# Gate and up weights of each expert in two halves of the contraction, with a semaphore for each half

**Trace summary.** One profiled execution on the slowest core, in us unless ns is written; L12 is line 12 of the kernel. 1 busy time (PEld: TensorE's weight loads), 2 busy tenths in 40 slices (PEclk: granted clock), 3 DMA queues, 4 the chain that ended last, 5 costly groups with the idle time before them and its releaser, 6 DMA issues.

```text
span 1121.6 us, 12724 instructions
## 1 busy us (share of the span) xinstructions
PE 1012.5 (90%) x4414; PEld 506.8 (45%) x4415; DVE 471.5 (42%) x1141; ACT 227.6 (20%) x416; POOL 232.2 (21%) x133
## 2 busy tenths in 40 slices
PE   4798867999899997999989999999999699979983
PEld 2344535777545453444444444444444244434431
DVE  0347857777347663233223333333233133313225
ACT  2124435555500201111111111111111011101101
POOL 1036667000000001122112212222122112112210
PEclk9899888999999998999999999999999899989998
DMA  9914434700300358998999999999999899989433
GB/s 370 398 69 155 161 134 171 327 2 2 120 19 19 145 204 350 328 323 304 359 384 373 334 399 314 403 377 380 384 376 368 323 379 383 349 315 367 145 102 153
DMA packets 55910, 296.37 MB, mean 264 GB/s; under 512 B 12066, under 2 KB 12322, under 8 KB 28834
## 3 DMA queue, kind: packets, MB, share of 16 engines
q1 hardware_dynamic: 31940, 199.02, 44.4%
q10 hardware_dynamic: 8928, 62.92, 13.9%
q0 software_dynamic: 14976, 33.59, 12.0%
HBM read 280.79 MB, written 35.65 MB: 282 GB/s over the span
## 4 chain that ended last, share of the span: by engine, by line
PE 68%; DMA 18%; DVE 8%; ACT 2%; issue 2%; another core or an unknown queue 1%; SPq 0%; ACTq 0%; POOLq 0%; DVEq 0%
PE psum L1094 18%; PE psum L1235 10%; PE psum L1100 7%; PE psum L1070 5%; PE psum L1253 4%; DMA ring<-in_w_up_dram 4%; DMA xres<-in_w_up_dram 4%; PE psum L999 4%; PE psum L1211 3%; PE psum L1011 3%; PE psum L960 3%; PE psum L1023 3%; DVE stat L1388 3%; DMA xm<-h_rows,gidx 3%; DMA cm<-h_rows,gidx 2%
## 5 line engine op out<-in xcount | busy, mean ns | idle before, releaser
L1094 PE MATMUL psum<-ring,lnr 128*128 128x512 f32 x352 | 155.8, 595 | 1.3 <-ACT lnr L832 1.0
L615 POOL DMA_INDIRECT acc_rows<-xm,sidx x52 | 83.0, 1596 | 265.1 <-DVE sidx L1711 231.1
L1235 PE MATMUL psum<-ring,lnr 128*64 128x512 f32 x384 | 132.4, 609 | 3.4 <-DMA xres<-in_w_up_dram 3.4
L1699 DVE SCALAR_TENSOR_TENSOR pmix<-psum,iw,pmix 128x256 f32<-128x256 f32 x52 | 25.1, 484 | 260.5 <-ACT pmix L849 260.5
L1719 DVE TENSOR_TENSOR xm<-psum,joint 128x1024 f32<-128x1024 f32 x52 | 63.7, 1224 | 99.1 <-PE psum L1100 65.3
L832 ACT ACTIVATE lnr<-psum 128x512 f32<-128x512 f32 x104 | 56.4, 595 | 232.9 <-PE psum L1211 221.2
L1094 PEld LDWEIGHTS psum<-ring,lnr 128*128 128x128 f32 x352 | 65.6, 192 | 75.9 <-issue 74.8
L568 POOL TENSOR_TENSOR joint<-ring,joint 128x4096 f32<-128x4096 f32 x8 | 73.0, 9119 | 105.1 <-ACT ring L709 105.1
L849 ACT ACTIVATE pmix<-psum 128x256 f32<-128x256 f32 x52 | 20.0, 384 | 345.7 <-PE psum L1094 209.8
L1100 PE MATMUL psum<-kq,vr 128*128 128x512 f32 x160 | 73.4, 602 | 0.0
L1235 PE MATMUL psum<-joint,lnr 128*64 128x512 f32 x112 | 54.5, 643 | 17.8 <-DMA ring<-in_w_up_dram 17.8
(11 more groups left out here) (252 smaller groups left out, 1443.0 us busy)
## 6 DMA issues: line engine op xcount, KB each, us to landing
ring<-in_w_gate_dram SPq DMA_DIRECT2D x43, 1024.0 KB, 13.6
ring<-in_w_up_dram SPq DMA_DIRECT2D x43, 1024.0 KB, 25.2
kq<-in_w_down_dram ACTq DMA_DIRECT2D x28, 1024.0 KB, 11.1
ring<-in_w_down_dram ACTq DMA_DIRECT2D x20, 1024.0 KB, 11.2
ring<-in_w_mod_dram SPq DMA_DIRECT2D x8, 2048.0 KB, 7.2
joint<-in_w_gate_dram SPq DMA_DIRECT2D x11, 1024.0 KB, 9.3
joint<-in_w_up_dram SPq DMA_DIRECT2D x11, 1024.0 KB, 23.8
xres<-in_w_gate_dram SPq DMA_DIRECT2D x10, 1024.0 KB, 14.1
```

Source lines behind the costliest of these rows:

```text
L615: nc.gpsimd.indirect_dma_start(out=acc_rows[0:rows, :], out_offset=bass.IndirectOffsetOnAxis(ap=sidx[:, i % 2:i % 2 + 1], axis=0), in_=ysb ...
L1094: last = mm(PS[bank].rearrange("p (u f) -> p u f", u=2), lhs(c), w[:, :, c, :], start=(c == 0), stop=(c == DC - 1))
L1235: last = mm(PS[i % 2][r, :].rearrange("p (u f) -> p u f", u=2), x[:, P * c + HALF * h:P * c + HALF * h + HALF], w[h][:, :, c, :], start=(c ...
```

**Old kernel.**

| | us |
|---|---|
| median of 3 runs | 1125.66 |
| lowest and highest | 1124.87, 1129.53 |
| the profiled execution's own time | 1123.69 |
| its span in the profile | 1121.6 |
| TensorE matmul busy in the span | 1012.5 (90%) |
| VectorE busy | 471.5 (42%) |
| GpSimd busy | 232.2 (21%) |
| ScalarE busy | 227.6 (20%) |
| granted TensorE clock, mean | 0.967 of full |

**Computes.**

```python
def moe_ffn(h, w_router, router_bias, w_gate, w_up, w_down, ws_gate, ws_up, ws_down):
    ...   # sigmoid scores, the best 4 of 8 groups, the best 8 of 64 experts, weights wr
    def expert_block(out, blk):
        tok, wr, e = blk
        rows = xpad[tok]
        y = (jax.nn.silu(rows @ w_gate[e]) * (rows @ w_up[e])) @ w_down[e]
        return out.at[tok].add((y * wr[:, None]).astype(out.dtype)), None
```

**Patch.** Each load of gate and of up becomes two, of 4 of the 8 contraction chunks each: 128 rows of 4 kB. They are issued in the order gate first half, up first half, gate second half, up second half. The first halves count on the buffer's semaphore, the second halves on six semaphores that loads of the modulation weights used before (four of them end at 32, two at 64). The product waits for the first halves before chunk 0 and for the second halves before chunk 4. The experts' overflow code at the end (loads `over_gu`) is as before.

```diff
@@ block.sync
             for e in range(FIXED):
-                sp.dma_start(gu_flat[e][:, 0:2048], gate_v[e]).then_inc(ld_gu[e], 16)
-                sp.dma_start(gu_flat[e][:, 2048:4096], up_v[e]).then_inc(ld_gu[e], 16)
+                for h, landed in enumerate((ld_gu[e], (ld_wa + ld_wb)[e])):
+                    n = slice(1024 * h, 1024 * h + 1024)
+                    sp.dma_start(gu_flat[e][:, 0:2048][:, n], gate_v[e][:, n]).then_inc(landed, 16)
+                    sp.dma_start(gu_flat[e][:, 2048:4096][:, n], up_v[e][:, n]).then_inc(landed, 16)
@@ load_gu
             def load_gu(j):
+                half2 = (ld_wa + ld_wb)[GU_BUF[j]]
                 g = gu_flat[GU_BUF[j]]
                 ex = sp.value_load(perm_i[0:1, LOADS[j]:LOADS[j] + 1], min_val=0, max_val=E - 1)
-                sp.dma_start(g[:, 0:2048].rearrange("p (o n) -> p o n", o=1), gate_v[bass.ds(ex, 1)].rearrange("o p n -> p o n")).then_inc(ld_gu[GU_BUF[j]], 16)
-                sp.dma_start(g[:, 2048:4096].rearrange("p (o n) -> p o n", o=1), up_v[bass.ds(ex, 1)].rearrange("o p n -> p o n")).then_inc(ld_gu[GU_BUF[j]], 16)
+                for h, landed in enumerate((ld_gu[GU_BUF[j]], half2)):
+                    n = slice(1024 * h, 1024 * h + 1024)
+                    sp.dma_start(g[:, 0:2048][:, n].rearrange("p (o n) -> p o n", o=1), gate_v[bass.ds(ex, 1)].rearrange("o p n -> p o n")[:, :, n]).then_inc(landed, 16)
+                    sp.dma_start(g[:, 2048:4096][:, n].rearrange("p (o n) -> p o n", o=1), up_v[bass.ds(ex, 1)].rearrange("o p n -> p o n")[:, :, n]).then_inc(landed, 16)
@@ gate_up
                 x, w = xT[i % 2], weights_of(i, gu_w, GU_BUF)
-                if whole(i):
-                    swiglu_in(i % 2, lambda c: x[:, P * c:P * c + P], w[0]).then_inc(gu_mm, 1)
-                else:
-                    for c in range(DC):
+                for c in range(DC):
+                    if c == DC // 2:
+                        for slot, count in uses(i, GU_BUF, GU_TURN):
+                            pe.wait_ge((ld_wa + ld_wb)[slot], 32 * count + (32 if slot < 4 else 64))
+                    if whole(i):
+                        last = mm(PS[i % 2].rearrange("p (u f) -> p u f", u=2), x[:, P * c:P * c + P], w[0][:, :, c, :],
+                                  start=(c == 0), stop=(c == DC - 1))
+                    else:
                         for h in range(2):
                             r = slice(HALF * h, HALF * h + HALF)
                             last = mm(PS[i % 2][r, :].rearrange("p (u f) -> p u f", u=2), x[:, P * c + HALF * h:P * c + HALF * h + HALF],
                                       w[h][:, :, c, :], start=(c == 0), stop=(c == DC - 1))
-                    last.then_inc(gu_mm, 1)
+                last.then_inc(gu_mm, 1)
```

**Predicted.** TensorE was taken to bound the expert loop, with DMA transfers close behind. Of at most 10.4 us at four waits it counted 4.5 us gain, nothing for rows or issues, giving 1121 us, range 1112 to 1131 us.

**Outcome.** New time over old: 1.0052, so slower.

The change makes the kernel slower by half a per cent: 1134.61 us median of 20 runs (1129.09 to 1140.36) against 1128.03 us (1124.13 to 1132.61, 20 runs), a ratio of 1.0052 with a 95% interval of 1.0033 to 1.0071. The profiled execution took 1140.36 us (span 1138.4 us), the slowest of its 20. The profile before is of an execution of 1123.69 us, so the two traces differ by 16.7 us where the medians differ by 6.6; the traces show the mechanism, the ratios its size.

What follows compares the result with a forecast made beforehand.

Steps and rivals of the forecast that it cites:

- What bounds the expert loop: In the expert loop, TensorE sets the end, busy for 52.38 of 55 us from 780 us, with DMA transfers close behind.
- The early start: At four waits for gate and up, multiplying the first half while the second lands: at most 10.4 us, 4.5 us counted.
- the last large one: The wait for weights near 998 us: the only large wait whose gain, 3.5 us, was taken as certain.
- time won at one wait is waited again at a later one: Late weights land by the bytes queued ahead of them, so time won at a wait is waited again at the next.
- I count nothing for the rows: Gate and up loads: 4 kB rows ran at 415 GB/s and 8 kB rows at 419, so smaller rows cost 0 us.
- issues are hidden because SyncE mostly waits: Twice as many issues and 64 more TensorE waits cost nothing, since SyncE mostly waits for TensorE.
- The way to the other side: Saturated stretch: half-size gate and up rows lose turns or cost 3% more, 10 us, giving 1132 us; chance of slower 0.20.

**Why the prediction was wrong.**

It forecast 1121 us, faster, with a range of 1112 to 1131 us; the change gave 1134.61 us, slower by 0.52% (0.33 to 0.71).

**What bounds the expert loop** was read rightly as far as it went: TensorE sets the end with the DMA engines close behind. But near-full engines were used only to limit the gain, and not to price what the change adds to them. In the loop of the kernel before the engines are busy for 0.97 of 480 to 730 us and 0.90 of 730 to 1080 us.

**The early start**, in which the first half of the product runs while the second half of the weights lands, was forecast to give 4.5 us, since of four waits for weights only the last large one counts. It gives about 5.4 us (1 to 10): with the loads changed but all weights awaited before the product, the kernel took 1138.88 us (1.0100 of before), with the early start 1134.61 us (1.0052). The size held, within a wide interval. That it comes from the last wait is not shown: in the two profiled executions the product after three of the large waits began 3.3, 5.5 and 3.1 us sooner with the early start, and after the last one at the same time (1050.41 against 1050.33 us). That time won at one wait is waited again at a later one is what these traces show; that the last wait keeps it, they don't.

**"I count nothing for the rows" is the step that failed.** It rested on two stretches of 4 and 6 us, before the expert loop and with one queue alone, in which 4 kB rows ran at 415 GB/s and 8 kB rows at 419 GB/s. In the whole execution the packets of SyncE's queue took 30 us more of each engine's time for the same 199 MB (528.2 instead of 498.0 us), while the down weights, whose 8 kB rows were left alone, took the same share of the loop in both kernels (24.9%). Per row: a packet of 8 kB took 322 ns in the mean, two of 4 kB 348 ns. Over the loop, from 480 to 1060 us, rate over busy share was 373 GB/s with 8 kB rows, 362 with 4 kB rows from two issues, 358 in the changed kernel, and 343 with 2 kB rows from eight issues. The sum lacked this term. In time, without the early start, it came to 11 us (1.0%, 0.64 to 1.37), against a forecast gain of 4.5 us.

**That issues are hidden because SyncE mostly waits** did not hold either. SyncE waited for TensorE for 412.6 us of 480 to 1060 us before, and for 112.4 us in the changed kernel, where its issues follow one another for most of the time from 727 to 1016 us. With 4 kB pieces from only two issues per expert the kernel took 1131.72 us, 1.0037 (1.0012 to 1.0062) of before, and SyncE's queue 18.2 us more packet time; with four issues, all awaited, 1.0100 (1.0064 to 1.0137) and 30.8 us. So about 0.4% comes with the size of the pieces and about 0.6% (0.2 to 1.1) with the form in four issues. The long issues look like a result of full DMA engines: with the down weights' transfers cut to an eighth, the changed kernel's issues of up took at most 1.65 us, and the four issues cost nothing that could be seen. Whether the held-up SyncE costs time of its own while the engines are full is not shown.

**The main cause** is that smaller rows in more issues need more time of DMA engines that have little to spare (busy for 0.95 of 480 to 1060 us before, 0.98 in the changed kernel). With the down weights' transfers cut to an eighth in both kernels, which makes the outputs wrong but frees the engines, the changed one took 1087.62 us and the one before 1089.15 us, the same within the noise, although its weight queue still took 26 us more packet time. Where the engines are full, the weights come later: TensorE's waits for them in the profiled executions rose from 21.2 to 43.0 us, and after the long ones it ran at a lower clock for a while (granted 0.88 instead of 1.00 from 780 to 835 us). Of the 31 us that the loads add without the early start only 11 reached the time (1.0%); the rest fits into what was idle.

**The way to the other side** was named, as "gate and up rows of half the size lose turns [...] or cost more each", with 3% of their transfer time, 10 us, and 1132 us. (By its own terms the sum is 1121 + 10 = 1131 us.) The 10 us came close to the 11 us of the loads without the early start, but partly by luck: the packet time of the queue grew by 6%, 30 us, and about a third of it reached the time, where the prediction had 3% and let all of it through. It was given too little weight: 1132 us lay outside the stated range. The queue also lost turns. The down weights landed after 9.7 and 9.9 us instead of 11.1 and 11.2 in their two largest groups, and gathered rows sooner too, with the same bytes. The packets of down took as long as before, so the longer packet time of gate and up is a cost beside the order of turns; how much of the later landing of gate and up is due to each was not taken apart.

**A gain that was not foreseen:** gathered rows landed sooner, 8.4 us after the issue instead of 10.6 in the median of the largest group, and TensorE's waits for them fell from 6.2 to 1.3 us. From 483 to 720 us the profiled changed kernel won 5.5 us. The gathers have rows of 4 kB, on GpSimd's queue. By the Trainium skill, page "DMA: Bandwidth & Descriptors", section "Queues, rings and completion order", each engine takes turns between its queues packet by packet. The traces agree in direction: with weight packets of 8, 4 and 2 kB, the gathers landed after 10.6, 8.4 and 7.1 us. With two issues of 4 kB pieces the same group of gathers landed after 8.5 us too, so it is the size of the pieces and not the number of issues.

**Open** is why the same 4 kB pieces take longer when they come in four issues. The 2048 more packets that complete a transfer are too short for it, 10 ns each and so 1.3 us per engine, of 12.6 us more. The order in which the halves are read from memory was changed together with the number of issues, and so was the semaphore; they were not taken apart. The 1% between 415 and 419 GB/s was of different tensors at different times. The first three experts' gate and up weights, which are most of what is loaded then, with one queue alone, give a fairer pair: 419 GB/s from 196 to 202 us and 416 from 202 to 215 us before, 411 and 406 in the changed kernel, so 2% was there with one queue.

**What to carry to other kernels.**

Where the DMA engines are full, price a split of the loads by the time of the packets, and read it over the whole stage where it will act, with the queues that run there; a rate read from a few microseconds of a single queue hides it. Of such packet time 23 to 37% reached the kernel's time here. A split that lets a product start early gives at most half a product at a wait, and what it gives can be waited again later; set this against the packets of all loads, most of which never are late. The same change cost nothing that could be seen where the engines had a tenth of their time idle.

**What the hardware showed.**

- In the weight queue a packet of 8 kB took 322 ns in the mean, one of 4 kB 170 ns (two issues) or 174 ns (four), one of 2 kB 94 ns (eight). From 630 to 780 us nearly full engines moved 377 GB/s with rows of 8 kB, 369 with 4 kB from two issues and 346 with 2 kB. By the Trainium skill, page "DMA: Bandwidth & Descriptors", section "Specifications", transfers of 512 B or more run at line rate. Here that holds only roughly: the step from 8 to 2 kB cost 8% in that stretch, and 8% in rate over busy share of the whole loop (373 to 343).
- A load of 8 kB rows to partitions 0 to 63 and then one to 64 to 127, instead of one to all 128, made the kernel 24% slower; from 630 to 780 us the engines were wholly busy at 259 GB/s instead of 377. By the Trainium skill, page "SBUF — State Buffer", section "Door 1: The DMA port swizzle (why `[64,N]` ≈ `[32,N]`)", 64 neighbouring partitions are reached through 8 of 16 ports; the direction agrees with this run. The packets of down, which kept their 128 partitions, grew as well, to 522 ns from 323.
- SyncE's issues of up took 0.38 to 6.0 us from 480 to 1060 us before (median 0.45 in the largest group), and up to 12.3 us in the changed kernel (median 1.34). With the down weights' transfers cut, they took at most 0.93 us before and 1.65 us changed, so in these runs the issues are long only where the DMA engines are full; that they wait for room in the queue is a reading of this, not shown.
